# Summing the residual and two expert rows of a token: accumulating gathers against products with the identity

## The diff under test

Every expert row is gathered by a plain indirect DMA into a buffer of its own (18 buffers of 4 KB per partition). TensorE multiplies residual, first and second expert rows of a tile by the identity and lets the three products sum in a PSUM tile of two banks, of which there are four in turn. The residual of tile t is entered two tiles ahead of the expert rows of tile t-2, and from the fifth tile on waits until VectorE has read the tile that held the same banks four tiles before. VectorE reads statistics and the first step of the normalisation from PSUM, and writes to `xf[t]`.

```diff
@@ -2380,15 +2380,17 @@
 
 def phase_final(nc, c):
     d = c.d
-    LAGT = 3
+    RINGX, LEADX = 4, 2
     with ExitStack() as ctx:
         def buf(name, shape):
             return sb(nc, ctx, name, shape)
         stats, mv = buf("stats2", [P, 12]), buf("mv2", [P, TILES, 2])
         std, rstd, eps = buf("std2", [P, TILES]), buf("rstd2", [P, TILES]), buf("eps2", [P, 1])
+        eo = [[buf(f"eo{t}{j}", [P, D]) for j in range(2)] for t in range(TILES)]
+        px = [ctx.enter_context(nc.psum_tensor(f"psum_x{i}", [P, D], F32)) for i in range(RINGX)]
         e_in = [c.sem(f"f_ein{i}") for i in range(TILES)]
-        var_ready, std_ready, norm, y_ready, y_out, chain, init = (c.sem("f_" + n) for n in (
-            "var", "std", "norm", "y", "yout", "chain", "init"))
+        summed, var_ready, std_ready, norm, y_ready, y_out, chain, init = (c.sem("f_" + n) for n in (
+            "summed", "var", "std", "norm", "y", "yout", "chain", "init"))
         with nc.Block() as block:
             @block.sync
             def _(sp):
@@ -2399,21 +2401,32 @@
 
             @block.gpsimd
             def _(pool):
-                def add(t, j):
+                for t in range(TILES):
+                    for j in range(2):
+                        r = rows_of(t)
+                        pool.indirect_dma_start(eo[t][j][0:r, :], None, d["expert_out"],
+                                                bass.IndirectOffsetOnAxis(ap=c.slots[0:r, j, t:t + 1], axis=0)).then_inc(e_in[t], 16)
+
+            @block.tensor
+            def _(pe):
+                def add(t, src, first, last):
                     r = rows_of(t)
-                    if j == 0:
-                        pool.wait_ge(c.xf_in[t], 16)
-                    else:
-                        pool.wait_ge(e_in[t], 16)
-                    pool.indirect_dma_start(c.xf[t][0:r, :], None, d["expert_out"],
-                                            bass.IndirectOffsetOnAxis(ap=c.slots[0:r, j, t:t + 1], axis=0),
-                                            compute_op=ALU.add).then_inc(e_in[t], 16)
-
-                for t in range(TILES + LAGT):
+                    for h in range(2):
+                        mm = pe.matmul(px[t % RINGX][0:r, h * 512:(h + 1) * 512], c.consts[0:r, C_ID, 0:r],
+                                       src[0:r, h * 512:(h + 1) * 512], start=first, stop=last)
+                    return mm
+
+                for t in range(TILES + LEADX):
                     if t < TILES:
-                        add(t, 0)
-                    if t >= LAGT:
-                        add(t - LAGT, 1)
+                        pe.wait_ge(c.xf_in[t], 16)
+                        if t >= RINGX:
+                            pe.wait_ge(norm, t - RINGX + 1)
+                        add(t, c.xf[t], True, False)
+                    if t >= LEADX:
+                        u = t - LEADX
+                        pe.wait_ge(e_in[u], 32)
+                        add(u, eo[u][0], False, False)
+                        add(u, eo[u][1], False, True).then_inc(summed, 1)
 
             @block.scalar
             def _(act):
@@ -2430,19 +2443,19 @@
                 dve.wait_ge(c.ln_in, 32)
                 for t in range(TILES + 1):
                     if t < TILES:
-                        r, xn = rows_of(t), c.xf[t]
-                        dve.wait_ge(e_in[t], 32)
+                        r, x = rows_of(t), px[t % RINGX]
+                        dve.wait_ge(summed, t + 1)
                         if t >= 1:
                             dve.wait_ge(var_ready, t)
                         for i in range(2):
-                            st.mark(dve.bn_stats(stats[0:r, i * 6:i * 6 + 6], xn[0:r, i * 512:(i + 1) * 512]))
+                            st.mark(dve.bn_stats(stats[0:r, i * 6:i * 6 + 6], x[0:r, i * 512:(i + 1) * 512]))
                         st.wait()
                         dve.bn_aggr(mv[0:r, t, :], stats[0:r, :]).then_inc(var_ready, 1)
                     if t >= 1:
                         u = t - 1
-                        r, xn = rows_of(u), c.xf[u]
+                        r, x, xn = rows_of(u), px[u % RINGX], c.xf[u]
                         dve.wait_ge(var_ready, u + 1)
-                        dve.scalar_tensor_tensor(out=xn[0:r, :], in0=xn[0:r, :], scalar=mv[0:r, u, 0:1], in1=c.lng2[0:r, :],
+                        dve.scalar_tensor_tensor(out=xn[0:r, :], in0=x[0:r, :], scalar=mv[0:r, u, 0:1], in1=c.lng2[0:r, :],
                                                  op0=ALU.subtract, op1=ALU.mult).then_inc(norm, 1)
                         dve.wait_ge(std_ready, u + 1)
                         st.link(dve.reciprocal(rstd[0:r, u:u + 1], std[0:r, u:u + 1]))
```

## The program it belongs to

```python
def layer_norm(x, g, b):
    mu = jnp.mean(x, -1, keepdims=True)
    var = jnp.mean(jnp.square(x - mu), -1, keepdims=True)
    return (x - mu) * lax.rsqrt(var + LN_EPS) * g + b
...
    ffn = hier_moe(h2, ...)        # two expert rows per token, weighted and summed
    x = layer_norm(ALPHA * x + (1 + gt2) * ffn, ln2_g, ln2_b)
```

## Where the time went without the edit

| | |
|---|---|
| Median of 3 runs | 2262.39 us (2262.16 to 2266.0) |
| The profiled execution, its own time | 2266.18 us |
| Its span, first to last instruction | 2264.4 us |
| TensorE busy | 1903.4 us (84%) |
| VectorE busy | 962.6 us (43%) |
| ScalarE busy | 595.5 us (26%) |
| GpSimd busy | 438.5 us (19%) |
| Mean granted TensorE clock | 0.908 of full speed |
| Start of the last phase's chain | 2197.98 us |

### Profiler output for the unedited kernel

One profiled execution on the slowest core, in us unless ns is written; L12 is line 12 of the kernel. 1 busy time (PEld: TensorE's weight loads), 2 busy tenths in 40 slices (PEclk: granted clock), 3 DMA queues, 4 the chain that ended last, 5 costly groups with the idle time before them and its releaser, 6 DMA issues. The chain is left out here.

```text
span 2264.4 us, 28701 instructions
## 1 busy us (share of the span) xinstructions
PE 1903.4 (84%) x10605; PEld 1501.6 (66%) x10606; DVE 962.6 (43%) x2103; ACT 595.5 (26%) x1224; POOL 438.5 (19%) x247
## 2 busy tenths in 40 slices
PE   5587999999999997699897599999978943999970
PEld 1387998989899897587774278888844521444430
DVE  5736557564755757314443411111115450333326
ACT  1443435445253543224443300010000000111100
POOL 2611121121212111111000021212103223111123
PEclk8698999999999998799997899999989966999985
DMA  7310111111011010260334640111042243766658
GB/s 287 114 52 19 51 33 41 53 31 51 31 51 54 19 54 3 85 228 27 131 125 143 223 160 32 51 32 46 23 168 93 96 187 117 279 259 250 252 170 208
DMA packets 68688, 245.20 MB, mean 108 GB/s; under 512 B 9022, under 2 KB 17438, under 8 KB 63462
## 3 DMA queue, kind: packets, MB, share of 16 engines
q1 hardware_dynamic: 58120, 208.90, 25.6%
q0 software_dynamic: 6720, 22.30, 4.0%
q10 hardware_dynamic: 3744, 12.59, 1.4%
HBM read 184.99 MB, written 61.40 MB: 109 GB/s over the span
## 5 line engine op out<-in xcount | busy, mean ns | idle before, releaser
L143 PE MATMUL bk<-hT_high,w_high 128*128 128x352 f32 x768 | 278.1, 362 | 7.4 <-POOL blk L824 7.4
L144 PE MATMUL bk<-hT_low,w_high 128*128 128x352 f32 x768 | 256.0, 333 | 0.0
L145 PE MATMUL bk<-hT_high,w_low 128*128 128x352 f32 x768 | 255.3, 332 | 0.0
L2280 PE MATMUL psU<-wgu,xgT 128*128 x400 | 178.5, 600 | 2.0 <-DVE xgT L2358 2.0
L143 PEld LDWEIGHTS bk<-hT_high,w_high 128*128 128x128 f32 x768 | 152.7, 199 | 7.7 <-POOL blk L824 7.5
L143 PE MATMUL pm<-hT_high,wg_high 128*128 128x352 f32 x384 | 137.7, 359 | 19.3 <-POOL wg_low L1746 19.3
L144 PEld LDWEIGHTS bk<-hT_low,w_high 128*128 128x128 f32 x768 | 152.4, 198 | 0.0
L145 PEld LDWEIGHTS bk<-hT_high,w_low 128*128 128x128 f32 x768 | 151.1, 197 | 0.0
L2280 PEld LDWEIGHTS psU<-wgu,xgT 128*128 128x128 f32 x400 | 76.9, 193 | 98.8 <-issue 98.8
L1898 PE MATMUL py<-wo,mixT 128*128 128x512 f32 (+1 forms) x288 | 129.0, 608 | 12.8 <-DMA wo<-in_w_out 12.8
L795 POOL TENSOR_TENSOR w_low<-wraw,w_high 128x1024 fp32r<-128x1024 f32 x30 | 72.1, 2404 | 305.8 <-DVE col L1067 170.8
(11 more groups left out here) (397 smaller groups left out, 3860.3 us busy)
## 6 DMA issues: line engine op xcount, KB each, us to landing
wgu<-in_w_gu SPq DMA_DIRECT2D x16, 2048.0 KB, 10.4
tmp_expert_out<-zero_row SPq DMA_DIRECT2D x4, 4608.0 KB, 16.5
wraw<-in_w_gdn SPq DMA_DIRECT2D x32, 512.0 KB, 3.6
wdn<-in_w_dn SPq DMA_DIRECT2D x16, 1024.0 KB, 12.7
tmp_expert_out<-ob ACTq DMA_DIRECT2D x24, 512.0 KB, 8.8
wm<-in_w_mod SPq DMA_DIRECT2D x8, 1024.0 KB, 12.9
wg<-in_w_gates SPq DMA_DIRECT2D x16, 512.0 KB, 4.2
wa<-in_w_att SPq DMA_DIRECT2D x12, 512.0 KB, 10.9
```

The source lines that it names most:

```text
L143: pe.matmul(out, lh, rh, start=start, stop=False)
L144: pe.matmul(out, lh, rl, start=False, stop=False)
L145: return pe.matmul(out, ll, rh, start=False, stop=stop)
L2280: mm = pe.matmul(psU[b][:, :], xgT[b][:, i, :], c.wgu[:, bass.ds(place, 1), i, :].rearrange("p a c -> p (a c)"), start=(i == 0), stop=(i = ...
```

## Timing with the edit

Run time went up by 0.83%.

The changed kernel takes 2281.58 us in the median of 4 runs (2280.32 to 2283.92), the kernel before 2262.27 us (2261.43 to 2266.0, 4 runs). The ratio is 1.0083 with a 95% interval of 1.0066 to 1.0101: about 19 us slower. The forecast was 2276 us, 2267 to 2294.

What follows compares the result with a forecast made beforehand. TensorE's products and bank waits bound the last phase: tile 0 at 2210.5, then 5.1, five 8.2 and two 3.4 give 2263.5; tail 9.0 and backlog 0.6 give 2273, clock 6 gives 2279 against 2264.4. Predicted 2276 us, 2267 to 2294.

Steps and rivals of the forecast that it cites:

- five turns: Tiles 4 to 8 of the last phase: 8.2 us each at full clock, 9.1 us at clock 0.85.
- The stall: TensorE waiting for banks at tiles 4 to 8 while VectorE does statistics, aggregation and first normalisation: 2.65 us each.
- restart: Time added after the wait for banks at each of tiles 4 to 8: about 0.4 us.
- The product of 512 float32 columns: One TensorE product in the last phase: 0.86 us at full clock, six per tile, 5.1 us.
- The clock: TensorE, busy 5.1 of 8.2 us in the last phase, was to run at 0.85, adding some 6 us.
- The start: Opening of the last phase: tile 0 complete near 2208 instead of 2216 us, summed at about 2210.5.
- tail: VectorE's work from the last statistics to the end of the span: 9.0 us.
- The opposite case: Banks free without stalling TensorE: 5.1 us turns, phase end near 2258, time about 2256 us; faster given chance 0.08.

## Afterwards

### Why the prediction was right

- The kernel was forecast as slower, at 2276 us, 14 us more than before, and measured 2281.58, 19.3 us more. **The main cause is the wait for PSUM banks between TensorE and VectorE, and the slow clock that follows it.** TensorE asked for the banks of a tile immediately after handing over the tile whose statistics VectorE takes before it frees them. It stood 2.87 us in each of five turns, and products behind each stop ran at a granted clock of 0.50, half speed. With VectorE's two steps in the other order, and nothing else changed, the last phase took 58.1 us instead of 84.7, and the kernel 2254.38 us (0.9964 of the kernel before, 0.9947 to 0.9981): a slower kernel becomes a faster one. Of these 26.6 us the five turns gave 24.7; 2.1 came from VectorE having less left to do at the end. A second way to the same end bears it out: with VectorE's order kept and the residual entered one tile ahead instead of two, four of the five waits went and the phase took 64.3 us.
- The stall was forecast as 2.65 us of VectorE's steps and about 0.4 of restart, a term that no row showed; TensorE stood 2.87 us. The product of 512 float32 columns was taken as 0.86 us from the experts' rows; where nothing stood in the way a turn of six products took 5.15 us, 0.86 each. With TensorE kept busy during the wait, at full clock, a turn took the 8.2 us that stall and products together had been forecast to take.
- The clock was the term that was mis-sized. The prediction took 0.85 as the mean, from a stretch of another phase that was busy 3.90 of 5 us, more than the 5.1 of 8.2 us expected here, and added 6 us; a stretch as busy but behind idleness had shown 0.61. A turn was to last 9.1 us. It lasted 9.95, with 7.1 us of products at a mean clock of 0.76 where the same six at full clock, after a stop, take 5.4. With TensorE kept busy during the wait by three spare products (which change the sum), the clock stayed at 1.00, a turn took 8.2 us and the phase 75.7: the clock cost 9.0 us, not 6. By the turns alone it is 10.2 us, five of 8.2 being 41.0 against the 51.2 measured; the run with the spare products lost 1.4 us to a tile that VectorE took late. The fifth turn was the worst, 11.7 us, with a whole window of 5 us at 0.50. The Trainium skill, page "TensorE: Matmul & The Clock Gate", section "A second HAM failure mode: psum-queue depth-cycling", describes a kernel in which TensorE's short idle times from cycling through PSUM banks made the clock go to and fro; the granted clock of 0.50 and 1.00 within one turn here agrees.
- The start came out near the forecast by luck. Tile 0 was to be summed 12.5 us into the phase (2210.5 less 2198); its statistics began after 11.5 us (2206.44 less 2194.97). The expert rows were to be there after 10 us, and with four products of 0.86 behind them the prediction's own terms make 13.4, not 12.5. In fact rows were there after 7.0 us in the run that entered the residual one tile ahead instead of two, where TensorE waited for them: a plain issue took 0.94 us where the accumulating one had taken 1.59, and the rows lay there 5.1 us after the second issue had begun, where the prediction had added 5.6 us to its end. In the changed kernel TensorE was itself what the start waited for, a path that the prediction did not have: the residuals of three tiles came first and took until 7.8 us into the phase, at a mean clock of 0.67. The difference of 1.0 us hid a part of the clock's error.
- The sum closes on the trace: 11.5 us to the first statistics, 5.1 to the second, 51.2 for five turns (2211.52 to 2262.76), 8.0 to the statistics of the last tile and 9.0 of tail make 84.8 us; the span has 84.7. The prediction's terms made 81, with the clock's error as the largest difference.
- That the products lie on the path at all is right too: with one addend per tile instead of three (two products of 512 columns instead of six) VectorE set the pace with 3.98 us per tile and the last phase took 50.2 us. Against 66.3 before, the plain gathers without the larger sum would have given 16 us. The change handed all of that and 18 us more to TensorE.
- The opposite case, banks that come free without a stall, had been priced at 2256 us, 6 us less than before. The kernel with VectorE's other order measured 2254.38, or 0.9964 of the kernel before, 8 us less; 2.1 us of that are VectorE's shorter end, which that price did not include.

Open: in three of the four kernels tried VectorE took one tile 1.4 to 4.7 us late, in two of them with the wait marked "remote". The DMA share was 1.02 to 1.03 there, from the gathers, and in the run that entered the residual one tile ahead instead of two an instruction packet lay in the same stretch. That code loading was held up behind the gathers is a guess; it was not tried.

### What to carry to other kernels

When a ring of buffers joins two engines, ask in which step the consumer frees a buffer and what it does ahead of that: here a ring of four, whose release came behind the next tile's statistics and which was asked for right after that tile was handed over, meant a full stop in every turn. Swap the consumer's steps or ask for the buffer one turn later before adding work. For TensorE price each stop twice, since stops of 2.87 us in every turn brought the following products to half speed for part of the turn. And a sum moved from DMA to TensorE in float32 cost 0.86 us here for each product of 512 columns; six of them, 5.1 us a tile, were more than the 3.98 us that VectorE needed for the rest.

### What the runs showed of the hardware

Gathers that add to their destination moved data at half the speed of plain ones at equally full DMA engines. The same window, first of the kernel before, then of the changed one (columns as in the windows above; the last two are DMA share and GB/s):

```profile
2205.00:2215.00 10.00, 0.00 (x0) 0.00 (x0) 0.00 (x0) 0.00 (x0) 8.48 (x6) 0.50 1.04 204
```

```profile
2205.00:2215.00 10.00, 7.13 (x17) 3.04 (x16) 4.92 (x9) 1.87 (x3) 7.57 (x9) 0.94 1.02 409
```

The Trainium skill, page "Collectives: The Full Stack", section "The bandwidth ceiling: the fold count and why AG ≠ RS ≠ AR", gives for collectives the reason that an add in the DMA path reads two sources; the ratio of 409 to 204 GB/s here is the same factor of two, though no run here shows the reads themselves. The median landing fell from 12.2 to 5.5 us, and the issue on GpSimd from a mean of 1599 to 932 ns, which had not been expected.

The clock fell near the end of TensorE's stops, not at a fixed place. In the changed kernel, with a stop of 2.87 us in each turn, it went to 0.50 from about 0.6 us ahead of the end (first stop) to about 0.9 us behind it (fifth), a little later in every turn. The length of a stop alone does not decide it. One of 1.58 us left the clock at 1.00; one of 2.36 us was followed by 1.2 us of products at 0.94 and then by 0.50. With two products of 512 columns a tile TensorE stood 2.03 us before each tile three times in a row; the clock stayed at 1.00 after the first two and fell after the third. That kernel's windows, of the third stop and of the products behind it (columns as above):

```profile
2216.75:2218.77 2.02, 0.00 (x0) 0.03 (x1) 1.96 (x4) 0.29 (x1) 0.00 (x0) 1.00 1.06 387
2218.78:2221.10 2.32, 2.32 (x4) 0.64 (x4) 2.32 (x3) 0.00 (x0) 0.00 (x0) 0.80 0.58 226
```
